# A shorter sample stage, an earlier half of w_down, and the sample rows last in the output layers

## The diff under test

In the sample stage `q` is spread over the partitions by four matmuls rather than by DMA; the bound's steps are done between the products of that stage rather than ahead of its barrier; the attention's rows go to `ATT` straight from 32 partitions, no longer through `SATT` and `o4`; the first own tile of `x` is loaded there. Four pieces of `w_down` are issued in the last 13 half blocks of the attention. In the output stage the sample rows are tile 16: four tiles go ahead of `up(0)`, round 11 brings two, the sample's `up` matmuls stand in `up(3)` and its `down` in round 12. The first four tiles' scale and offset of the first norm go from VectorE to GpSimd, and `group_norm` is split in two, with half of it ahead of the layer norm's end.

```diff
 def sp_sample(e):
+    e.wait_ge(s_zero, 1)
+    e.dma_start(out=ATT[T + 4:T + 128, :], in_=att_ns[0:124, :]).then_inc(s_out, 16)
...
-    e.dma_start(out=SATT, in_=o32[S32, :]).then_inc(s_satt, 16)
-    e.wait_ge(s_satt, 16)
-    e.dma_start(out=o4[0:4, :], in_=SATT.rearrange("(b h) d -> b (h d)", h=8)).then_inc(s_o4, 16)
-    e.wait_ge(s_atts, 1)
-    e.dma_start(out=ATT[T:T + 128, :], in_=att_ns).then_inc(s_out, 16)
+    e.dma_start(out=ATT[T:T + 4, :].rearrange("b (h d) -> (b h) d", h=8), in_=o32b[S32, :]).then_inc(s_out, 16)

 def pool_sample(e):
+    load_own(e, 0)

 def dve_sample(e, own):
...
+        bound(b + 1)
+        e.wait_ge(s_qbc, b + 1)
         for i in range(3):
             k = 3 * b + i
-            own.up(e.tensor_tensor(out=prod2[k % 2], in0=taps[k][:, 0:512], in1=qbc[:, b, :], op=ALU.mult))
+            own.up(e.tensor_tensor(out=prod2[k % 2], in0=taps[k][:, 0:512], in1=ps[4 + b], op=ALU.mult))

 def pe_sample(e):
+    for b in range(4):
+        e.matmul(ps[4 + b], lhsT=delta[0:4, b:b + 1].broadcast_to([4, 128]), rhs=sq_f[0:4, :],
+                 start=True, stop=True).then_inc(s_qbc, 1)

 def pool_second(e):
+        if H >= 81 and H % 4 == 1 and H < NH:
+            b = (H - 81) // 4
+            if b == 0:
+                e.wait_ge(s_pj, place["kr", P_OWN + 15] + 1)
+            load_down(e, b)

+def brought(rd):
+    return [4 + rd] if rd < 11 else [15, SMP] if rd == 11 else []

 def pe_output(e):
-    for q in range(5):
+    for q in range(4):
         mix(q)
         gated(q + 1)
         if q:
             x1_transposes(q - 1)
-    x1_transposes(4)
+    x1_transposes(3)
     for rd in range(16):
-        a = 5 + rd
         if rd % 4 == 0:
             up(rd // 4)
-        if a < NQ:
-            if a == 6:
-                e.wait_ge(s_yads, 2)
+        for a in brought(rd):
             mix(a)
-        if a + 1 < NQ:
-            gated(a + 1)
+            if a + 1 < NQ:
+                gated(a + 1)
         if rd == 0:
+            e.wait_ge(s_wd, 128)
+        if rd == 12:
             down_sample()
         down(rd)
-        if a < NQ:
+        for a in brought(rd):
             x1_transposes(a)

 def ln1(q):
...
-    own.up(layer_norm(1, q))
...
+    layer_stats(q)
+    if q + 2 < NQ:
+        group_stats(q + 2)
+    if q < 4:
+        layer_norm(1, q).then_inc(s_ln0, 1)
+    else:
+        own.up(layer_norm(1, q))
+    if q + 2 < NQ:
+        group_norm(q + 2)

 def pool_output(e, own):
-    for q in range(5):
+    for q in range(4):
+        affine1(q)
         gate(q + 2)
-        for b in ((0, 1), (2, 3), (4, 5), (6,), (7,))[q]:
-            e.dma_start(out=wdn[:, 4 * b:4 * b + 4, :].rearrange("p c n -> p (c n)"), in_=w_down[b]).then_inc(s_wd, 16)
+        load_down(e, 4 + q)
```

More of the change, by code:

```diff
@@ L160, in build @@
     SQv = SQ.ap()
-    SATT = dscr("SATT", [32, 64], F32).ap()
     def v_rows(t, base, step, cols=VROW):
@@ L265, in build @@
     att_ns = ay.get(512, BF16)
-    o4 = ay.get(512, F32)
     prod1 = ay.get(64, F32)
@@ L275, in build @@
     o32 = ax.get(64, F32)
+    o32b = ax.get(64, BF16)
     sm = ax.get(8, F32)
@@ L281, in build @@
     S32 = slice(0, 32)
+    x0_at = ay.off
     ax.off = after_ret
@@ L297, in build @@
     o_st = [ay.get(512, F32) for _ in range(2)]
-    xown = [ay.get(1024, BF16).rearrange("p (c t) -> p c t", c=8) for _ in range(3)]
-    ob_in = [ay.get(VROW, F32) for _ in range(4)]
+    xown = [ay.get(1024, BF16).rearrange("p (c t) -> p c t", c=8) for _ in range(2)]
     rden = [ay.get(8, F32) for _ in range(2)]
     att_st = [ay.get(512, BF16) for _ in range(2)]
+    assert ay.off <= x0_at
+    ay.off = x0_at
+    xown.insert(0, ay.get(1024, BF16).rearrange("p (c t) -> p c t", c=8))
+    ob_in = [ay.get(VROW, F32) for _ in range(4)]
     ax = Arena(X, 65536)
@@ L629, in pe_first @@
                 flip(x)
[L631 to L638, removed]
     def act_read(e, u):
@@ L918, in build @@
     s_qbc = sem("sample_q_spread")
+    s_zero = sem("zeros_written")
     s_lg = sem("sample_logits")
@@ L940, in sp_sample_loads @@
     def sp_sample_loads(e):
-        for b in range(4):
-            e.dma_start(out=qbc[:, b, :], in_=bass.AP(SQ, b * 512, [[0, 128], [1, 512]])).then_inc(s_qbc, 16)
         for k, dst in enumerate((q32, k32, v32)):
@@ L954, in sp_sample @@
         e.wait_ge(s_o32, 1)
-        e.dma_start(out=SATT, in_=o32[S32, :]).then_inc(s_satt, 16)
-        e.wait_ge(s_satt, 16)
-        e.dma_start(out=o4[0:4, :], in_=SATT.rearrange("(b h) d -> b (h d)", h=8)).then_inc(s_o4, 16)
-        e.wait_ge(s_atts, 1)
-        e.dma_start(out=ATT[T:T + 128, :], in_=att_ns).then_inc(s_out, 16)
-        e.wait_ge(s_out, 80)
+        e.dma_start(out=ATT[T:T + 4, :].rearrange("b (h d) -> (b h) d", h=8), in_=o32b[S32, :]).then_inc(s_out, 16)
+        e.wait_ge(s_out, 96)
@@ L962, in pool_sample, with load_own, bound @@
+    def load_own(e, i):
+        if i >= 3:
+            e.wait_ge(s_pj, place["kr", P_OWN + i - 3] + 1)
+        e.dma_start(out=xown[i % 3].rearrange("p c t -> p (c t)"), in_=xt[NHALO + i]).then_inc(s_xo[i % 3], 16)
     def pool_sample(e):
+        load_own(e, 0)
         e.tensor_scalar(out=krot_f, in0=krot_f, scalar1=float(128.0 ** -0.5), scalar2=None, op0=ALU.mult).then_inc(s_krs, 1)
     def dve_sample(e, own):
+        def bound(step):
+            if step == 0:
+                e.wait_ge(s_nrd, 12)
+                own.up(e.tensor_reduce(out=mfin[0:8, 0:1], in_=mxn[0:8, 5:12:2], axis=AX.X, op=ALU.max))
+                own.up(e.tensor_reduce(out=mfin[0:8, 1:2], in_=mxn[0:8, 4:12:2], axis=AX.X, op=ALU.max))
+                own.up(e.tensor_reduce(out=mfin[0:8, 2:3], in_=mxn[0:8, 0:4], axis=AX.X, op=ALU.max))
+                own.hold(e)
+                e.tensor_tensor(out=mfin[0:8, 1:2], in0=mfin[0:8, 1:2], in1=mfin[0:8, 2:3], op=ALU.max).then_inc(s_vm, 1)
+            elif step == 1:
+                e.wait_ge(s_pm, 1)
+                e.tensor_reduce(out=mfin[0:2, 2:3], in_=ps[0][0:2, 0:8], axis=AX.X, op=ALU.max).then_inc(s_vm, 1)
+            elif step == 2:
+                e.wait_ge(s_pm, 2)
+                own.up(e.tensor_copy(out=mfin[0:1, 5:7], in_=ps[0][0:1, 8:10]))
+                own.hold(e)
+                e.tensor_tensor(out=mfin[0:1, 3:4], in0=mfin[0:1, 5:6], in1=mfin[0:1, 6:7], op=ALU.mult).then_inc(s_vm, 1)
+            elif step == 3:
+                e.wait_ge(s_am, 1)
+                e.tensor_scalar(out=mfin[0:1, 4:5], in0=mfin[0:1, 3:4], scalar1=-1.005, scalar2=None, op0=ALU.mult).then_inc(s_vm, 1)
+            else:
+                e.wait_ge(s_pm, 3)
+                e.tensor_copy(out=negm, in_=ps[0][:, 16:17]).then_inc(s_vm, 1)
+        bound(0)
@@ L966, in dve_sample @@
         own.up(e.memset(oret_s, 0.0))
-        own.up(e.memset(att_ns, 0.0))
+        e.memset(att_ns, 0.0).then_inc(s_zero, 1)
         own.up(e.memset(pz_hi.rearrange("p i b m -> p (i b m)"), 0.0))
@@ L1048, in dve_sample @@
         own.hold(e)
-        e.tensor_scalar(out=o32[S32], in0=o32[S32], scalar1=sm[S32, 5:6], scalar2=None, op0=ALU.mult).then_inc(s_o32, 1)
-        e.wait_ge(s_o4, 16)
-        e.tensor_copy(out=att_ns[0:4, :], in_=o4[0:4, :]).then_inc(s_atts, 1)
+        e.tensor_scalar(out=o32b[S32], in0=o32[S32], scalar1=sm[S32, 5:6], scalar2=None, op0=ALU.mult).then_inc(s_o32, 1)
     def act_sample(e):
@@ L1055, in act_sample @@
         e.activation(out=qTs, in_=ps[2].rearrange("p (h t) -> p h t", h=4)[:, :, 0:4], func=AF.Copy).then_inc(s_qTs, 1)
+        e.wait_ge(s_vm, 3)
+        e.activation(out=mfin[0:1, 3:4], in_=mfin[0:1, 3:4], func=AF.Sqrt).then_inc(s_am, 1)
         e.wait_ge(s_mx, 1)
@@ L1063, in pe_sample @@
         ins.then_inc(s_ptr, 1)
+        e.wait_ge(s_vm, 1)
+        e.transpose(ps[0][0:2, 0:8], mfin[0:8, 0:2], identf[0:8, 0:8]).then_inc(s_pm, 1)
+        e.wait_ge(s_vm, 2)
+        e.transpose(ps[0][0:1, 8:10], mfin[0:2, 2:3], identf[0:2, 0:2]).then_inc(s_pm, 1)
+        e.wait_ge(s_vm, 4)
+        e.matmul(ps[0][:, 16:17], lhsT=onesf[0:1, :], rhs=mfin[0:1, 4:5], start=True, stop=True).then_inc(s_pm, 1)
         e.wait_ge(s_qTm, 1)
@@ L1073, in pe_sample @@
         for b in range(4):
+            e.wait_ge(s_lg, 3 * b + 3)
             for h in range(4):
@@ L1156, in build @@
     vt_count = [256, 256, 128, 128] + [64] * 4 + [96] * 2
+    s_wd = sem("w_down_in")
     s_sco = sem("att_scores")
@@ L1239, in sp_second @@
             e.wait_ge(s_attw[s], 16 * 8)
-        e.wait_ge(s_out, 96)
+        e.wait_ge(s_out, 112)
     def pe_second(e):
@@ L1427, in dve_second, with load_down @@
                 out(H // 2 - 1)
+    def load_down(e, b):
+        e.dma_start(out=wdn[:, 4 * b:4 * b + 4, :].rearrange("p c n -> p (c n)"), in_=w_down[b]).then_inc(s_wd, 16)
     def pool_second(e):
[L1430 to L1436, removed]
+        load_own(e, 1)
         for H in range(NH + 1):
@@ L1440, in pool_second @@
                 if i + 2 < 16:
-                    load_x(i + 2)
+                    load_own(e, i + 2)
```

(162 more changed lines are left out.)

25 lines of the change are left out of this document (removed).

## What the kernel has to compute

```python
u = x @ w_in                       # q_a k_a v_a | q_r k_r v_r g_r
o_att = mix_dilations(...)         # 8 heads x 64; (window, dilation) (128,1) (512,4) (2048,16)
o_ret = retention(rotary(q_r), rotary(k_r), v_r)     # 4 heads x 128
y_ret = silu(g_r) * norm(o_ret)    # per head
x1 = LN1(alpha * x + concat(o_att, y_ret) @ w_out)
y = LN2(alpha * x1 + relu(x1 @ w_up) ** 2 @ w_down)
# sample tokens: the same, one query each against cached keys and values and a cached state
```

## Baseline

| what | before |
|---|---|
| time, median of 3 runs | 1293.81 us (1291.04 to 1300.8) |
| profiled execution: its own time, its span | 1302.06 us, 1300.4 us |
| busy: TensorE, VectorE, ScalarE, GpSimd | 1068.7, 578.9, 370.1, 514.5 us |
| chain that ended last | TensorE 60%, DMA 14%, VectorE 8% |
| input projections | 0 to 331.7 us |
| sample stage | 331.7 to 381.5 us |
| attention and retention | 381.5 to 653 us |
| output layers before the first `up` matmul | 653 to 746.1 us |
| GpSimd's DMA queue, over the span | 74.24 MB in 36.4% of the 16 DMA engines' time |
| `w_down` on it | 8 issues of 1024 KB, 15.0 us median to landing |
| `w_up` on it | 64 issues of 512 KB, 5.7 us median to landing |
| an affine tensor_tensor of GpSimd, 128x1024 | 2358 ns |

### Its profile

One profiled execution on the slowest core, in us unless ns is written; L12 is line 12 of the kernel. 1 busy time (PEld: TensorE's weight loads), 2 busy tenths in 40 slices (PEclk: granted clock), 3 DMA queues, 4 the chain that ended last, 5 costly groups with the idle time before them and its releaser, 6 DMA issues.

```text
span 1300.4 us, 22701 instructions; the slowest of 8 cores (1279.8 to 1300.4 us)
## 1 busy us (share of the span) xinstructions
PE 1068.7 (82%) x6998; PEld 542.6 (42%) x6998; DVE 578.9 (45%) x1442; ACT 370.1 (28%) x567; POOL 514.5 (40%) x640
## 2 busy tenths in 40 slices
PE   2688899999339989887533399998999899989995
PEld 1345455433215555454411144444444444444442
DVE  0242334334636878778646500475037602760022
ACT  0122222222005656655511222021321132213200
POOL 5274555121003344345211166132763276316622
PEclk9798899999669999999567699998999999999997
DMA  9889965975245668674389988122872278107401
GB/s 145 132 132 160 146 105 105 192 162 137 80 101 145 165 146 194 180 202 121 96 213 190 208 140 139 33 82 81 145 131 98 73 137 148 58 35 118 83 33 49
DMA packets 99357, 163.90 MB, mean 126 GB/s; under 512 B 12604, under 2 KB 54844, under 8 KB 98216
## 3 DMA queue, kind: packets, MB, share of 16 engines
q0 software_dynamic: 31952, 74.24, 36.4%
q1 hardware_dynamic: 64976, 79.79, 22.1%
q10 hardware_dynamic: 2312, 8.41, 1.6%
HBM read 196.74 MB, written 39.88 MB: 182 GB/s over the span
## 4 chain that ended last, share of the span: by engine, by line
PE 60%; DMA 14%; DVE 8%; SPq 6%; issue 5%; POOL 3%; ACT 2%; POOLq 1%; DVEq 0%; ACTq 0%
PE pp L1615 18%; PE pp L1642 17%; PE pp L571 9%; PE pp L547 5%; PE pp L1588 4%; DMA arenaX<-w_in 2%; DMA arenaZ<-GS 2%; DMA vp<-arenaY 2%; SPq L1212 2%; PE pp L1260 2%; DMA arenaY<-FSC 2%; SPq L1192 2%; DMA OB<-arenaX 1%; DMA arenaY<-c_cs 1%; ACT arenaX L1337 1%
## 5 line engine op out<-in xcount | busy, mean ns | idle before, releaser
L571 PE MATMUL pp<-arenaX,arenaY 128*128 128x512 bf16 (+2 forms) x1080 | 251.2, 379 | 21.9 <-DMA arenaX<-w_in 10.7
L1615 PE MATMUL pp<-arenaY 128*128 128x512 bf16 x1024 | 235.1, 389 | 13.1 <-ACT arenaY L1698 13.1
L1642 PE MATMUL pp<-arenaX,arenaY 128*128 128x512 bf16 x1024 | 223.1, 379 | 2.2 <-POOL arenaY L1866 2.2
L1866 POOL TENSOR_TENSOR arenaY<-arenaY 128x512 bf16<-128x512 f32 x128 | 132.4, 1035 | 100.3 <-ACT arenaY L1715 100.3
L571 PEld LDWEIGHTS pp<-arenaX,arenaY 128*128 128x128 bf16 x1080 | 99.6, 100 | 138.4 <-issue 48.5
L1615 PEld LDWEIGHTS pp<-arenaY 128*128 128x128 bf16 x1024 | 99.4, 99 | 132.6 <-issue 24.6
L1642 PEld LDWEIGHTS pp<-arenaX,arenaY 128*128 128x128 bf16 x1024 | 99.6, 98 | 121.1 <-issue 3.1
L1337 ACT ACTIVATE arenaX<-pp,negm 128x1024 bf16<-128x1024 f32 x96 | 107.1, 1116 | 135.1 <-PE pp L1260 127.6
L852 POOL TENSOR_TENSOR arenaY<-arenaY 128x256 bf16<-128x256 f32 (+4 forms) x76 | 47.1, 620 | 219.7 <-DVE arenaY L752 219.4
L1715 ACT ACTIVATE arenaY<-pp 128x512 f32<-128x512 f32 x128 | 76.4, 597 | 164.4 <-PE pp L1615 132.1
L547 PE MATMUL pp<-arenaY,arenaX 128*128 128x512 bf16 x384 | 86.7, 383 | 28.7 <-DMA arenaY<-xt 24.5
(11 more groups left out here) (194 smaller groups left out, 1446.3 us busy)
## 6 DMA issues: line engine op xcount, KB each, us to landing
arenaY<-w_up POOLq DMA_DIRECT2D x64, 512.0 KB, 5.7
arenaY<-xt POOLq DMA_DIRECT2D x49, 256.0 KB, 8.1
arenaX<-VV SPq DMA_DIRECT2D x69, 130.0 KB, 3.8
arenaX<-w_down POOLq DMA_DIRECT2D x8, 1024.0 KB, 15.0
arenaX<-w_in POOLq DMA_DIRECT2D x28, 256.0 KB, 16.8
arenaX<-xt POOLq DMA_DIRECT2D x26, 256.0 KB, 9.6
arenaZ<-xo SPq DMA_DIRECT2D x11, 512.0 KB, 4.3
y_p<-arenaZ ACTq DMA_DIRECT2D x11, 512.0 KB, 2.6
```

The source lines that it names most:

```text
L571: ins = e.matmul(out[:, c0:512], lhsT=x_t[:, c, :], rhs=wj[j][:, c, c0:512], start=c == 0, stop=c == 7)
L1615: ins = e.matmul(ps[use % 4], lhsT=wup[rk % 4][:, k % 2, c, :], rhs=x1T[:, c, :], start=c == 0, stop=c == 7)
L1642: ins = e.matmul(ps[use % 4], lhsT=hT[:, c, t * 128:(t + 1) * 128], rhs=wdn[:, c, half * 512:(half + 1) * 512], start=c == 0, stop=c == 31)
L1866: e.tensor_tensor(out=hT[:, k, :], in0=relu_t[hk % 2], in1=relu_t[hk % 2], op=ALU.mult).then_inc(s_hT, 1)
```

## A guess before measuring

It took VectorE steps and DMA round trips to bound the sample stage, and full DMA engines the output stage's start. Terms -12 - 26 + 7.5 + 4 gave about -27 us, so 1267 us, range 1248 to 1284.

## Timing with the edit

Run time went down by 0.85%.

The changed kernel takes 1285.64 us, the median of 11 runs, against 1294.86 us of the kernel before. Two of the 11 runs were slowed on one die and are left out of the ratio, which is 0.9915 (95% interval 0.9894 to 0.9937), about 11 us less. The profiled execution took 1280.41 us, with spans of 1262.5 to 1278.5 us on its cores.

The account below looks back on a forecast made before the run.

Parts of the forecast that it names:

- The start of the output stage: Output stage, from the barrier to the first up matmul: two overlapping gains, counted together as 26 us.
- 25 us of DMA time: Output stage's start: half of w_down's DMA time of about 51 us, by bytes, would be gained.
- a tile's cycle of 12 us: Output stage's start: one tile fewer ahead of the first up matmul saves a cycle of some 12 us.
- The failed step: Output stage's start: half of w_down's DMA time, about 25 us, and a tile's some 12 us, overlapping, counted as 26 us.
- their place on a tile's path: Output stage: affines on GpSimd, two of 2358 ns a tile, lengthen a tile's path a little.
- The sample stage: Sample stage: fewer transfers at its end, the load of x and the spread of q together gain about 12 us.
- The load: Sample stage: the load of x, 5.83 us, comes in under the stage and gains about 5.5 us.
- the shorter store: Sample stage's end: two of three transfers and a copy go, one store of about 2 us stays; about 5 us gained.
- The term "1 to 3 us": Sample stage: four matmuls replace the 6.82 us DMA spread of q, VectorE filling part of the freed time; 1 to 3 us gained.
- The attention's end: Attention's end: four pieces of w_down just fit but share queues with branch sums and values; about 4 us lost.
- The 7.5 us given back: Output stage: sample's mix and transposes where TensorE is full, about 4.5 us, and a longer wait ahead of up(3), about 3.
- The way to no gain: Attention and output stage: attention loses 20 us, the GS wait stays, affines slow each tile; about 1300 us; slower: chance 0.05.

## Review

### Why the forecast of 1267 us was wrong

The forecast said 27 us faster; measured were 11 us (ratio 0.9915, 0.9894 to 0.9937). The direction was right, and so were the places where time would be won and lost. Three terms of the sum were off, one of its parts in sign, and what limits the stages once the transfers are gone was not in it.

What made the kernel faster is mostly half of w_down, loaded before the output stage. That part alone, in the kernel before, gave 0.9951 (about 6.4 us); the change without it gave 0.9968 (4.2 us of 1302), so taking it out of the changed kernel costs about 7 us of the 11. The early half shortens the stretch from the first mix to the first up matmul by 9.4 to 9.9 us (66.7 to 57.3 in the changed kernel, 76.8 to 66.9 in the one before). In the changed kernel alone it also shortens the stretch behind that by 6.3 us (550.1 to 543.8), as up(0) no longer waits for w_up behind w_down; in the kernel before, with its longer start, there was no such wait to remove (537.1 and 537.0). It costs about 6 to 7 us at the attention's end.

1. The start of the output stage was to gain 26 us, for 25 us of DMA time and a tile's cycle of 12 us. It gained 19.5 us. The failed step took the time of a removed transfer for time gained, and never asked what the engines need when the transfer is gone. The half of w_down was worth 10 us. Another 10 us (66.9 to 57.3) came from the tile, the affines (scale and offset of the first norm) on GpSimd and the split group norm together; no run takes these apart. What sets the 57.3 us is mainly VectorE: it works 44 of them on every core and stands idle until a DMA lands for 0.7 us in the mean. With all of w_down loaded in the output stage that idle time was 10.3 us, and this is what the early half took away. The affines on GpSimd hold VectorE up: a step on 4 columns took 2.31 us while GpSimd's affine of 2.34 us ran, and 0.16 us without it. The forecast had their place on a tile's path, but not that they stop VectorE. The Trainium skill (SBUF — State Buffer, "SBUF: two separate sides") says that VectorE and GpSimd share a pair of ports as an exclusive lock, and that the loser blocks for the whole instruction; the trace agrees, 2.31 us against 0.16. Taking away one limit alone gains nothing: with the second half of w_down not loaded at all, the stretch stayed at 57.5 us; with the affines back on VectorE, at 58.6, as VectorE then waited 5.9 us for loads. With both it fell to 54.0, and the chain was VectorE's own steps, about 11 us a tile, 3 of them the affines. So the affines' move took 12.8 us of work from VectorE in this stretch and brought about 17 us of hold-up.

2. The sample stage was to gain 12 us with the load of x; it gained about 6. The load (5.9 us) came as forecast, and the shorter store nearly: from VectorE's last step to the next stage it is now 1.6 us on every core, and was 5.6 to 7.1 us in the kernel before. The term "1 to 3 us" for spreading q by matmuls was wrong in sign: its four float32 matmuls took 7.16 us in front of everything else, and the first product came 9.2 us after the barrier on every core, against 5.6 to 8.5 us before (mean 6.8). The DMA of 6.82 us that the forecast took away was read on the slowest core; on the others it held the first product up for less. With transposes first and the spreads behind them, the stage took 4.0 us less (45.7 to 41.7), and the kernel, in three runs, 0.9848 of the time before. A further 1.7 us went behind the products (18.2 us to VectorE's last step before, 19.8 now, means): TensorE has the state's matmuls behind the bound's last step, for which it waited 8.55 us on core 3, and the transposes of the logits behind those. Moving the bound's steps out of the input stage gained nothing there: the input stage's barrier follows GpSimd, 7.5 us after its last instruction has ended in both kernels, and the stage takes 327.5 and 328.3 us in two runs with the steps in it, 322.1 to 330.6 in six without.

3. The attention's end was to lose 4 us and lost 7.0; with all of w_down loaded later it lost 1.0. The forecast had the queues shared; the piece it missed is that the blocks' stores, on SyncE's queue, became slow too: 7.8 us against 1.8, while w_down's pieces on GpSimd's queue filled the DMA engines to a share of 0.86. With two row buffers, GpSimd waited 20.4 us for them in five waits. The scores themselves were not delayed (258.2 us with the early half, 257.9 without). The Trainium skill (DMA: Bandwidth & Descriptors, "Queues, rings and completion order") says that each DMA engine serves its queues in turn; the trace fits this: SyncE's stores took 7.8 us beside GpSimd's queue, and 1.8 us without it.

4. The 7.5 us given back where TensorE is full were about right: the stretch from first up to last down grew by 6.7 us. The sample rows' mix took 3.61 us there, and ahead of up(3) TensorE waits 4.7 us before their transposes, where the longest wait ahead of an up was 3.9 us before.

The way to no gain that the forecast named (stores and sums delayed, the wait for GS staying, GpSimd's affines slowing each tile) was the right list of what eats the gain: the attention's end lost 7.0 us and not 20, a wait for a tile's loads of 16.30 us stood where one of 31.46 us had stood, and the affines did hold VectorE up. The stage means of one profiled execution, counted from the barrier, give 12.2 us and the ratio 11; the difference lies within the ratio's interval.

### What to carry to other kernels

A transfer taken out of a stretch is worth its time only down to the next limit: before it is counted, add up for each engine what it must do there, VectorE's steps per tile first. An operation moved to another engine is not gone if that engine can stop the first one: 12.8 us of affines left VectorE, and about 17 us of hold-up came. A load moved into a stage with spare DMA share made the small transfers of that stage slower, so look for stores whose buffers are few. And a chain put on an idle TensorE instead of a DMA queue is in order with all that stands behind it: put first what others wait for.

### What was not expected of the hardware

- A VectorE step on 128x4 elements took 2.31 us, and four scalings of 128x128 took 3.21 us, while GpSimd ran a 128x1024 float32 tensor_tensor of 2.34 us; without that they took 0.16 and 1.11 us.
- Between the end of GpSimd's last instruction of the input stage and the barrier lay 7.5 us in both kernels (the chain's 8.21 and 8.22 us begin with that instruction); at the attention's end the barrier came as GpSimd's last instruction ended, on the cores shown. What sets the 7.5 us stays open.
- Spreading 4x512 float32 over 128 partitions took eight matmul instructions of about 0.9 us each (7.16 us in all), as long as the DMA of 6.82 us that it replaced; the granted clock over these 7.16 us was 0.50, the lower of the two levels (1.2 GHz).
